# Operand sums of a seven-product matmul moved from VectorE to GpSimd, with the queues of VectorE and ScalarE written in another order

## The chip, the cores and the metric

The kernel runs on one core of a Trainium2 chip. The metric is the device time in microseconds (us) of one execution. Engines are named as in the profile: PE (TensorE matmul), PEld (its weight loads), DVE (VectorE), ACT (ScalarE), POOL (GpSimd) and SP (the queue that issues most DMAs). Each engine works through its own queue in order and stands still where a semaphore that its next instruction waits for has not reached its value.

## The reference: what is computed

The trunk has two layers on an input of 512 tokens by 1024 features in float32. Layer 0 mixes tokens with an SSD scan, layer 1 with causal pooling. Each is followed by the same gated MLP, and this is the part that the change touches:

```python
def conv_ffn(u, w_up, conv_w, conv_b, w_down):
    h = u @ w_up.astype(u.dtype)              # 1024 -> 5632
    h = causal_depthwise_conv(h, conv_w, conv_b)   # width 3
    gate, val = jnp.split(h, 2, axis=-1)
    return (jax.nn.silu(gate) * val) @ w_down.astype(u.dtype)   # 2816 -> 1024

x = x + rms_norm(mix, norm_mix_post[i])
f = conv_ffn(rms_norm(x, norm_ffn_pre[i]), ...)
x = x + rms_norm(f, norm_ffn_post[i])
```

## The kernel before

Every float32 product is made of three fp32r passes. A value is split into a high part (`_hi`, a copy that rounds) and a low part (`_lo`, the value less its high part), and PE adds hi x hi, hi x lo and lo x hi (`three_passes`, lines 342 to 344). Weights come from HBM as slabs of 128x2048 (1 MB) into one of two buffers `raw`. ACT makes `w_hi` (`split_hi`, line 307), DVE makes `w_lo` (`split_lo`, line 312), each into one of two slots. SP issues the load of slab n + 2 once slab n is no longer read (`load`, line 301).

The up-projection of a layer has 22 slabs, worked off in 11 turns (`up_pe`, `up_act`, `up_dve`, index i). A turn takes a gate slab (the even one) and a value slab (the odd one), two blocks of 128 output features each, numbered q = 0 to 3. In turns 0 and 1 all four blocks are plain products of 24 matmuls with 512 columns. From turn `SEVEN0` = 2 to 10 the value slab is worked as a 2x2 block matrix product with seven half-size products instead of eight (`seven_pe`, 84 matmuls with 256 columns). It needs two kinds of operand sums:

- sums of the activations, once a layer: ten steps of 128x1024 (`combos_dve`, line 1221, tile `t_new`), which are then split into `t_hi` (ACT, line 1258) and `t_lo` (DVE, line 1264);
- sums of the quarters of the value slab, in place in `raw`, once a turn: four steps of 128x512 (`weights_sum_dve`, lines 1271 to 1277), which are then split in two halves into the slot that the gate slab has left (`weights_hi_act`, line 1284; `weights_lo_dve`, line 1290).

The seven products are joined on DVE in four steps (`sevens_dve`, lines 1304 to 1311, tile `val`). Then the conv runs: per block ACT does the last tap (`up_tap_act`, line 560) and DVE two more (`up_taps_dve`, line 569 twice), ACT takes SiLU of the gate blocks (`up_silu_act`, line 1342), and DVE multiplies (`up_mul_dve`, line 1384, two a turn). The gate's tap of the next turn waits for these products (semaphore `u_ready`), since the taps lie in `tmp`. The down-projection follows (`down_pe`, PE line 1075), its operand split by `down_hi_act` and `down_lo_dve` (line 1427).

The order of work on each engine is written out by hand, as calls in the block of that engine. PE's turn waits at three places that matter here: for `lo_ready` at the first block of a slab, for `ws_ready` before the products P7 and P5 (first half of the weight sums) and before P6 (second half), and for `t_ready7`, the activation sums, before P4. GpSimd has little to do: constants at the start, twelve additions of squares in the scan, one copy between the layers.

Of the kernel before, what the change touches and what calls it, by code (L numbers as in the profile page):

```python
# [16 lines left out]
def hybrid_trunk(nc, x, ssd_w_in, ssd_conv_w, ssd_conv_b, ssd_dt_bias, ssd_a_log, ssd_d, ssd_norm_w,  # L17
# [29 lines left out]
    UP_SLABS = FB  # L47
# [45 lines left out]
    with ExitStack() as ctx:  # L93
# [1119 lines left out]
            seven_product(pe, P6, summed(1, 1), combo(2)).then_inc(p_done, 1)  # L1213
            seven_product(pe, P3, summed(0, 1), h(1, 1)).then_inc(blk_done, 1)

        def combos_dve(dve, l, last):
            n = [6 * l]

            def step(out, a, b, op, ready=False):
                out = out.rearrange("p (k n) -> p k n", n=HALF)  # L1220
                ins = dve.tensor_tensor(out, a if a is not None else out, b, op)  # L1221
                n[0] += 0 if ready else 1
                ins.then_inc(t_sum if ready else t_step, 1)
                dve.wait_ge(*((t_sum, ready) if ready else (t_step, n[0])))
# [4 lines left out]
            dve.wait_ge(h_ready, 8 * (1 + 2 * l) + 8)  # L1229
            if last:  # L1230
                n[0] += 4
                dve.wait_ge(t_ready7, 4 * l + 1)
                step(t_sums(3), hi(1, 1), hi(0, 1), ALU.subtract)
                step(t_sums(3), None, lo(1, 1), ALU.add)
                step(t_sums(3), None, lo(0, 1), ALU.subtract, 4 * l + 4)
                return
            step(t_sums(1), hi(0, 1), hi(0, 0), ALU.subtract)
            step(t_sums(1), None, lo(0, 1), ALU.add)
            step(t_sums(1), None, lo(0, 0), ALU.subtract, 4 * l + 1)
            step(t_sums(2), hi(1, 1), view(t_sums(1)), ALU.subtract)  # L1240
            step(t_sums(2), None, lo(1, 1), ALU.add, 4 * l + 2)
            step(t_sums(4), view(t_sums(2)), hi(1, 0), ALU.subtract)
            step(t_sums(4), None, lo(1, 0), ALU.subtract, 4 * l + 3)

        T_ORDER = [1, 2, 4, 3]

# [17 lines left out]
                dve.tensor_tensor(combo_view(t_lo, j), t_sums(j), combo_view(t_hi, j).bitcast(F32),  # L1264
                                  ALU.subtract).then_inc(t_ready7, 1)

        def weights_sum_dve(dve, l, i):
            n, t = S_UP[l] + 2 * i + 1, SEVENS * l + i - SEVEN0
            a11, a21, a12, a22 = (quarter(raw[n % 2], m, k) for k in range(2) for m in range(2))
            dve.wait_ge(lo_ready, n + 1)  # L1270
            dve.tensor_tensor(a11, a11, a21, ALU.subtract).then_inc(w_step, 1)
            dve.wait_ge(w_step, 2 * t + 1)
            dve.tensor_tensor(a21, a21, a22, ALU.add).then_inc(w_sum, 1)
            dve.wait_ge(w_sum, 2 * t + 1)
            dve.tensor_tensor(a22, a22, a11, ALU.subtract).then_inc(w_step, 1)
            dve.wait_ge(w_step, 2 * t + 2)
            dve.tensor_tensor(a12, a12, a22, ALU.subtract).then_inc(w_sum, 1)
# [66 lines left out]
        def up_act(act, l, i):  # L1344
            n = S_UP[l] + 2 * i
            base = CB + 2 * FB * l + 4 * i
            if i < SEVEN0:
                for s in range(2):
                    if i:
                        split_hi(act, n + s + 1, (f_done, 4) if l == 0 and i == 1 and s == 0 else (blk_done, base + 2 * s))  # L1350
                    for j in range(2):
                        up_tap_act(act, l, i, 2 * s + j)
                    if s == 0:
                        for j in range(2):
                            up_silu_act(act, l, i, j)
                    if s == 0 and i == SEVEN0 - 1:
                        combos_hi_act(act, l, [3])
# [12 lines left out]
            if i == SEVEN0 + 2:  # L1370
                down_hi_act(act, l, 0)
# [14 lines left out]
        def up_dve(dve, l, i):  # L1386
            n = S_UP[l] + 2 * i
            if i < SEVEN0:
                for s in range(2):
                    if i:  # L1390
                        split_lo(dve, n + s + 1)
                    for j in range(2):
                        up_taps_dve(dve, l, i, 2 * s + j)
                    if s == 0 and i == SEVEN0 - 1:
                        combos_lo_dve(dve, l, [3])
                for j in range(2):
                    up_mul_dve(dve, l, i, j)
                if i == SEVEN0 - 1:
                    split_lo(dve, n + 3)
                    weights_sum_dve(dve, l, i + 1)  # L1400
                return
            if i == SEVEN0 + 3:
                down_lo_dve(dve, l, 0)
            weights_lo_dve(dve, l, i)
            up_taps_dve(dve, l, i, 0)
            up_taps_dve(dve, l, i, 1)
            split_lo(dve, n + 2)
            sevens_dve(dve, l, i)
            if i < UP_SLABS // 2 - 1:
                split_lo(dve, n + 3)  # L1410
                weights_sum_dve(dve, l, i + 1)
# [153 lines left out]
        def _(pool):  # L1565
# [91 lines left out]
        def _(act):  # L1657
# [68 lines left out]
            features_act(act, 1, 2)  # L1726
            features_act(act, 1, 3)

            combos_hi_act(act, 0, range(3))
            up_act(act, 0, 0)  # L1730
            up_act(act, 0, 1)
            for i in range(2, UP_SLABS // 2):
# [49 lines left out]
        def _(dve):  # L1782
# [155 lines left out]
```

## Time and profile before

| | |
|---|---|
| median of 3 runs (lowest, highest) | 1144.31 us (1143.68, 1144.35) |
| the profiled execution: own time | 1143.68 us |
| the profiled execution: span | 1141.8 us |
| mean granted clock of PE | 0.993 of full speed |
| busy share of the span | PE 98%, PEld 85%, DVE 75%, ACT 49%, POOL 3% |
| bytes read from HBM | 118.92 MB |

A row of the timeline gives the start of an instruction (or of several alike in a row, with "x" and their count) from the beginning of the span, how long it took, the engine, the line in the kernel, the operation, and the tiles written and read. In brackets stands the idle time of the engine ahead of it and who ended that. Where several are put together the time is from the start of the first to the end of the last. Neighbours overlap a little: an instruction can start some hundredths of a microsecond before the one ahead of it has ended. The share of busy time says little by itself: DVE has 75% over the whole span, but in the up-projection it is near 90%.

### The profile page before, as it was taken

Reading aid. Unit: us, or ns where it says so; the run is one execution under the profiler, and the core shown is the slowest. Engines: PE = TensorE matmul, PEld = TensorE weight load, DVE = VectorE, ACT = ScalarE, POOL = GpSimd, SP = SyncE. Lnnn points to the kernel's source line nnn. Section 1 sums busy time; section 2 is a strip of 40 time slices with the busy share of each in tenths; the row PEclk is TensorE's granted clock in tenths of the full one; section 3 lists DMA queues with packets and bytes.
Section 4 is the critical chain, followed back from the end, with each engine's and each line's share of the span. In section 5 each row is a group of like instructions: output and inputs, shape, how many; then the busy total and the mean of one; then the engine's idle time right before and its main releaser. Section 6 shows DMA issues by size and latency. Waiting matters only on the chain.

```text
span 1141.8 us, 15391 instructions
## 1 busy us (share of the span) xinstructions
PE 1118.8 (98%) x6378; PEld 971.7 (85%) x6378; DVE 859.4 (75%) x1011; ACT 565.1 (49%) x650; POOL 37.0 (3%) x93
## 2 busy tenths in 40 slices
PE   8999999999999979999999999999799999999998
PEld 7888888888888968899899888899589989988886
DVE  6778889999754886899998532699789999883235
ACT  5667676767533544444444332574444545532323
POOL 6000000000100000000000000000000000000000
PEclk9999999999999989999999999999899999999999
DMA  8244343433234113323324323512222422323321
GB/s 273 75 136 152 123 130 117 138 117 127 73 111 147 50 64 109 112 74 112 110 74 130 113 90 111 166 37 75 92 75 75 132 89 90 133 75 114 108 74 73
DMA packets 85412, 122.06 MB, mean 107 GB/s; under 512 B 4215, under 2 KB 71391, under 8 KB 85344
## 3 DMA queue, kind: packets, MB, share of 16 engines
q1 hardware_dynamic: 85162, 121.02, 31.9%
q8 instruction: 50, 0.82, 0.3%
q14 instruction: 18, 0.15, 0.0%
q10 hardware_dynamic: 182, 0.07, 0.0%
HBM read 118.92 MB, written 2.16 MB: 106 GB/s over the span
## 4 chain that ended last, share of the span: by engine, by line
PE 92%; DVE 5%; DMA 1%; ACT 1%; issue 1%; DVEq 0%; SPq 0%; ACTq 0%
PE bank L1075 27%; PE bank L342 18%; PE bank L344 18%; PE bank L343 18%; PE bank L550 4%; DVE t_new L1221 2%; PE bank L836 1%; DVE w_lo L312 1%; PE bank L788 1%; PE bank L827 1%; DVE tmp L569 1%; PE bank L778 1%; PE bank L466 1%; PE bank L1447 1%; DMA raw<-in_pool_w 0%
## 5 line engine op out<-in xcount | busy, mean ns | idle before, releaser
L342 PE MATMUL bank<-h_hi,w_hi 128*128 128x512 f32 (+1 forms) x856 | 315.9, 369 | 13.6 <-DVE w_lo L312 13.6
L344 PE MATMUL bank<-h_hi,w_lo 128*128 128x512 f32 (+1 forms) x856 | 312.2, 365 | 0.0
L343 PE MATMUL bank<-h_lo,w_hi 128*128 128x512 f32 (+1 forms) x856 | 312.2, 365 | 0.0
L312 DVE TENSOR_TENSOR w_lo<-raw,w_hi 128x2048 fp32r<-128x2048 f32 x90 | 206.0, 2289 | 17.4 <-ACT w_hi L307 16.2
L307 ACT ACTIVATE w_hi<-raw 128x2048 fp32r<-128x2048 f32 x90 | 171.8, 1909 | 58.4 <-PE bank L344 57.3
L342 PEld LDWEIGHTS bank<-h_hi,w_hi 128*128 128x128 f32 x856 | 162.8, 190 | 39.6 <-DVE w_lo L312 14.4
L344 PEld LDWEIGHTS bank<-h_hi,w_lo 128*128 128x128 f32 x856 | 162.6, 190 | 26.3
L343 PEld LDWEIGHTS bank<-h_lo,w_hi 128*128 128x128 f32 x856 | 162.9, 190 | 24.5
L569 DVE SCALAR_TENSOR_TENSOR tmp<-bank,par,tmp 128x511 f32<-128x511 f32 (+1 forms) x176 | 129.2, 746 | 25.5 <-ACT tmp L560 21.8
L1075 PE MATMUL bank<-w_hi,dn_hi 128*128 128x512 f32 x348 | 107.5, 390 | 0.2 <-DVE w_lo L312 0.2
L1075 PE MATMUL bank<-w_hi,dn_lo 128*128 128x512 f32 x348 | 107.3, 389 | 0.0
L1075 PE MATMUL bank<-w_lo,dn_hi 128*128 128x512 f32 x348 | 107.2, 389 | 0.0
L1427 DVE TENSOR_TENSOR dn_lo<-gated,dn_hi 128x1024 fp32r<-128x1024 f32 x22 | 26.9, 1224 | 105.1 <-ACT dn_hi L1423 105.1
L1284 ACT ACTIVATE w_hi<-raw 128x1024 fp32r<-128x1024 f32 x36 | 36.2, 1052 | 135.2 <-PE bank L344 135.2
L1423 ACT ACTIVATE dn_hi<-gated 128x1024 fp32r<-128x1024 f32 x22 | 23.3, 1058 | 137.6 <-PE bank L1075 137.6
L342 PE MATMUL bank<-t_hi,w_hi 128*128 128x256 f32 x288 | 81.6, 283 | 0.0
L344 PE MATMUL bank<-t_hi,w_lo 128*128 128x256 f32 x288 | 81.6, 283 | 0.0
L343 PE MATMUL bank<-t_lo,w_hi 128*128 128x256 f32 x288 | 81.6, 283 | 0.0
L560 ACT ACTIVATE tmp<-bank,par 128x512 f32<-128x512 f32 x76 | 55.9, 768 | 46.3 <-PE bank L344 35.9
L1075 PEld LDWEIGHTS bank<-w_hi,dn_hi 128*128 128x128 f32 x348 | 65.0, 188 | 14.2 <-DVE w_lo L312 1.0
L1075 PEld LDWEIGHTS bank<-w_hi,dn_lo 128*128 128x128 f32 x348 | 65.3, 188 | 13.6
L1075 PEld LDWEIGHTS bank<-w_lo,dn_hi 128*128 128x128 f32 x348 | 65.4, 188 | 13.6
(228 smaller groups left out, 1608.1 us busy)
## 6 DMA issues: line engine op xcount, KB each, us to landing
raw<-in_ffn_w_up SPq DMA_DIRECT2D x44, 1024.0 KB, 5.0
raw<-in_ffn_w_down SPq DMA_DIRECT2D x22, 1024.0 KB, 4.8
raw<-in_ssd_w_in SPq DMA_DIRECT2D x19, 1024.0 KB, 5.2
decay<-ac_dram SPq DMA_DIRECT2D x16, 512.0 KB, 5.3
raw<-in_ssd_w_out SPq DMA_DIRECT2D x8, 1024.0 KB, 4.9
from_start<-ac_dram SPq DMA_DIRECT2D x32, 128.0 KB, 4.4
xres<-in_x SPq DMA_DIRECT2D x4, 512.0 KB, 5.7
result<-xres SPq DMA_DIRECT2D x3, 512.0 KB, 2.6
```

The lines of the kernel that those rows point to most:

```text
L307: act.activation(w_parts(n)[0][:], raw[n % 2][:], ACT.Copy).then_inc(hi_ready, 1)
L312: dve.tensor_tensor(lo[:], raw[n % 2][:], hi[:].bitcast(F32), ALU.subtract).then_inc(lo_ready, 1)
L342: pe.matmul(dst, wh, xh, start=first, stop=False, **kw)
L343: pe.matmul(dst, wh, xl, start=False, stop=False, **kw)
L344: return pe.matmul(dst, wl, xh, start=False, stop=last, **kw)
L550: mm = pe.matmul(bank[:, 2 * s + j, ts], w[:, k, j * P:(j + 1) * P], x[:, k, ts], start=turn == 0 and k == 0, stop=turn == 2 and k == DB - 1)
L560: act.activation(tmp[:, slot, :], source, ACT.Identity, bias=b, scale=w).then_inc(conv_tap, 1)
L569: dve.scalar_tensor_tensor(tmp[:, slot, back:], source[:, 0:T - back], w, tmp[:, slot, back:], ALU.mult, ALU.add).then_inc(conv_part if j ...
L1075: mm = pe.matmul(bank[:, 2 * c + j, :], x[:, cs(c)], w[:, k, j * T:(j + 1) * T], start=start, stop=stop)
L1284: act.activation(w_hi[1 - w_slot(n)][:, part], raw[n % 2][:, part], ACT.Copy).then_inc(ws_hi_ready, 1)
L1423: act.activation(dn_hi[s % 2][:, :, :], gated[:, 2 * s:2 * s + 2, :], ACT.Copy).then_inc(dn_hi_ready, 1)
L1427: dve.tensor_tensor(dn_lo[s % 2][:, :, :], gated[:, 2 * s:2 * s + 2, :], dn_hi[s % 2][:, :, :].bitcast(F32), ALU.subtract).then_inc(dn_rea ...
```

## The change

Four things are done together.

1. The activation sums (`combos_pool`) and the weight sums (`weights_pool`) are issued by GpSimd instead of VectorE, with the same operations, operands and semaphores. On GpSimd's queue stand, per layer, seven steps of activation sums, the last three after `t_ready7` has been raised once, and then the weight sums of turns 2 to 10.
2. The splits of the activation sums (`combos_hi_act`, `combos_lo_dve`) move from ahead of turn 0 into turn 1, two in each half of it.
3. ACT's turn is put in another order: the value taps of the turn before come first, then the split of the value slab; the gate's first tap and its SiLU stand ahead of the weight sums' high parts, its second tap and SiLU behind them and ahead of the split of the next gate slab.
4. DVE's turn: the first gate block's taps stand ahead of the weight sums' low parts, and the value blocks' taps ahead of the split of the next value slab. At the end of layer 0's down-projection the split of the last operand (`down_lo_dve`) stands ahead of `pool_weights_dve` instead of behind it; the first `down_lo_dve` of a layer comes one turn earlier.

```diff
-        def combos_dve(dve, l, last):
+        def combos_pool(pool, l):
...
-                ins = dve.tensor_tensor(out, a if a is not None else out, b, op)
+                ins = pool.tensor_tensor(out, a if a is not None else out, b, op)
...
+            pool.wait_ge(t_ready7, 4 * l + 1)
+            step(t_sums(3), hi(1, 1), hi(0, 1), ALU.subtract)
+            step(t_sums(3), None, lo(1, 1), ALU.add)
+            step(t_sums(3), None, lo(0, 1), ALU.subtract, 4 * l + 4)
...
-        def weights_sum_dve(dve, l, i):
+        def weights_pool(pool, l, i):
             n, t = S_UP[l] + 2 * i + 1, SEVENS * l + i - SEVEN0
...
-            dve.wait_ge(lo_ready, n + 1)
-            dve.tensor_tensor(a11, a11, a21, ALU.subtract).then_inc(w_step, 1)
...
+            pool.wait_ge(lo_ready, n + 1)
+            pool.tensor_tensor(a11, a11, a21, ALU.subtract).then_inc(w_step, 1)
...
-            split_hi(act, n + 1, (blk_done, base))
             if i > SEVEN0:
                 for j in range(2):
                     up_tap_act(act, l, i - 1, 2 + j)
+            split_hi(act, n + 1, (blk_done, base))
+            up_tap_act(act, l, i, 0)
+            up_silu_act(act, l, i, 0)
+            if i == SEVEN0 + 2:
+                down_hi_act(act, l, 0)
             weights_hi_act(act, l, i)
-            up_tap_act(act, l, i, 0)
             up_tap_act(act, l, i, 1)
+            up_silu_act(act, l, i, 1)
             split_hi(act, n + 2, (blk_done, base + 3))
             first_seven_act(act, l, i)
-            up_silu_act(act, l, i, 0)
-            up_silu_act(act, l, i, 1)
...
-            if i == SEVEN0 + 3:
+            up_taps_dve(dve, l, i, 0)
+            if i == SEVEN0 + 2:
                 down_lo_dve(dve, l, 0)
             weights_lo_dve(dve, l, i)
-            up_taps_dve(dve, l, i, 0)
             up_taps_dve(dve, l, i, 1)
             split_lo(dve, n + 2)
             sevens_dve(dve, l, i)
+            for j in range(2):
+                up_taps_dve(dve, l, i, 2 + j)
             if i < UP_SLABS // 2 - 1:
                 split_lo(dve, n + 3)
-                weights_sum_dve(dve, l, i + 1)
-            for j in range(2):
-                up_taps_dve(dve, l, i, 2 + j)
...
+            combos_pool(pool, 0)
+            for i in range(SEVEN0, UP_SLABS // 2):
+                weights_pool(pool, 0, i)
             pool.wait_ge(tr_done, 8 * 2 + 2)
...
-            combos_dve(dve, 0, False)
-            combos_lo_dve(dve, 0, range(3))
-            combos_dve(dve, 0, True)
             up_dve(dve, 0, 0)
...
+            down_lo_dve(dve, 0, DOWN_SLABS - 1)
             pool_weights_dve(dve)
-            down_lo_dve(dve, 0, DOWN_SLABS - 1)
```

What stood in ACT's queue for one turn in the middle of the up-projection before (`w_hi` from 2048 columns is a slab's high part, from 1024 columns that of a weight sum, `tmp<-tmp` is SiLU):

```order
L307 ACTIVATE w_hi<-raw 128x2048 [waits blk_done,slab_in1]
L560 ACTIVATE tmp<-val,par 128x512 [waits u_ready,c_ready] x2
L1284 ACTIVATE w_hi<-raw 128x1024 [waits w_sum,blk_done]
L1284 ACTIVATE w_hi<-raw 128x1024 [waits w_sum]
L560 ACTIVATE tmp<-bank,par 128x512 [waits u_ready,blk_done] x2
L307 ACTIVATE w_hi<-raw 128x2048 [waits blk_done,slab_in0]
L1297 ACTIVATE val<-bank 128x256 [waits conv_done,blk_done]
L1342 ACTIVATE tmp<-tmp 128x512 [waits conv_done] x2
```

And what stands there now for one turn, at the same place:

```order
L560 ACTIVATE tmp<-val,par 128x512 [waits u_ready,c_ready] x2
L307 ACTIVATE w_hi<-raw 128x2048 [waits blk_done,slab_in1]
L560 ACTIVATE tmp<-bank,par 128x512 [waits u_ready,blk_done]
L1339 ACTIVATE tmp<-tmp 128x512 [waits conv_done]
L1281 ACTIVATE w_hi<-raw 128x1024 [waits w_sum,blk_done]
L1281 ACTIVATE w_hi<-raw 128x1024 [waits w_sum]
L560 ACTIVATE tmp<-bank,par 128x512 [waits u_ready,blk_done]
L1339 ACTIVATE tmp<-tmp 128x512 [waits conv_done]
L307 ACTIVATE w_hi<-raw 128x2048 [waits blk_done,slab_in0]
L1294 ACTIVATE val<-bank 128x256 [waits conv_done,blk_done]
```

The first gate tap and its SiLU have moved ahead of the weight sums' high parts, and both SiLUs ahead of the next gate slab's split, each with a wait for DVE (`conv_done`). DVE's queue for one turn before, from the split of the value slab on:

```order
L312 TENSOR_TENSOR w_lo<-raw,w_hi 128x2048 [waits hi_ready]
L1271 TENSOR_TENSOR raw<-raw 128x4x128 [waits lo_ready]
L1273 TENSOR_TENSOR raw<-raw 128x4x128 [waits w_step]
L1275 TENSOR_TENSOR raw<-raw 128x4x128 [waits w_sum]
L1277 TENSOR_TENSOR raw<-raw 128x4x128 [waits w_step]
L569 SCALAR_TENSOR_TENSOR tmp<-val,par,tmp 128x511 [waits conv_tap]
L569 SCALAR_TENSOR_TENSOR tmp<-val,par,tmp 128x510 [waits conv_part]
L569 SCALAR_TENSOR_TENSOR tmp<-val,par,tmp 128x511 [waits conv_tap]
L569 SCALAR_TENSOR_TENSOR tmp<-val,par,tmp 128x510 [waits conv_part]
L1384 TENSOR_TENSOR gated<-tmp 128x512 [waits conv_done,gate_silu] x2
L1290 TENSOR_TENSOR w_lo<-raw,w_hi 128x1024 [waits ws_hi_ready] x2
```

And in the changed kernel, from the end of the joining of the products on:

```order
L1308 TENSOR_TENSOR val<-val,bank 128x2x256 [waits c_step]
L569 SCALAR_TENSOR_TENSOR tmp<-val,par,tmp 128x511 [waits conv_tap]
L569 SCALAR_TENSOR_TENSOR tmp<-val,par,tmp 128x510 [waits conv_part]
L569 SCALAR_TENSOR_TENSOR tmp<-val,par,tmp 128x511 [waits conv_tap]
L569 SCALAR_TENSOR_TENSOR tmp<-val,par,tmp 128x510 [waits conv_part]
L312 TENSOR_TENSOR w_lo<-raw,w_hi 128x2048 [waits hi_ready]
L1381 TENSOR_TENSOR gated<-tmp 128x512 [waits conv_done,gate_silu] x2
L569 SCALAR_TENSOR_TENSOR tmp<-bank,par,tmp 128x511 [waits conv_tap]
L569 SCALAR_TENSOR_TENSOR tmp<-bank,par,tmp 128x510 [waits conv_part]
L1287 TENSOR_TENSOR w_lo<-raw,w_hi 128x1024 [waits ws_hi_ready] x2
L569 SCALAR_TENSOR_TENSOR tmp<-bank,par,tmp 128x511 [waits conv_tap]
```

The four sums have left the queue, the value slab's split stands behind the value taps, and the first gate block's taps stand ahead of the weight sums' low parts.

## Rows read from the trace of the kernel before

**Rows 1.** The head of the page: span, and busy time of each engine.
```profile
span 1141.8 us, 15391 instructions
PE 1118.8 (98%) x6378; PEld 971.7 (85%) x6378; DVE 859.4 (75%) x1011; ACT 565.1 (49%) x650; POOL 37.0 (3%) x93
```
**Rows 2.** Waits of PE: total us, times, the longest.
```profile
PE bank L342 <- DVE w_lo L312: 13.6, 2, 7.4
```
**Rows 3.** Timeline of PE around the first of these waits.
```profile
423.91 0.80 PE L342 MATMUL bank<-h_hi,w_hi 128*128 128x512 f32 x1 [6.23 <-DVE w_lo L312]
```
**Rows 4.** Stretches right behind both waits: engines' busy time, granted clock, DMA.
```profile
424.00:430.00 6.00, 6.00 (x16) 4.74 (x17) 3.90 (x5) 3.85 (x4) 0.00 (x0) 0.57 0.86 307
815.00:822.00 7.00, 7.00 (x24) 5.66 (x25) 4.71 (x6) 4.02 (x4) 0.00 (x0) 0.77 0.64 227
```
**Rows 5.** Timeline of PE: first matmul of turn 3, and of turn 4.
```profile
458.31 0.40 PE L342 MATMUL bank<-h_hi,w_hi 128*128 128x512 f32 x1
479.29 0.40 PE L342 MATMUL bank<-h_hi,w_hi 128*128 128x512 f32 x1
```
**Rows 6.** Timeline of DVE in turn 3.
```profile
458.58 0.69 DVE L1307 TENSOR_TENSOR val<-val,bank 128x512 f32<-128x512 f32 x1 [0.75 <-PE bank L344]
460.52 2.29 DVE L312 TENSOR_TENSOR w_lo<-raw,w_hi 128x2048 fp32r<-128x2048 f32 x1
462.85 0.69 DVE L1271 TENSOR_TENSOR raw<-raw 128x512 f32<-128x512 f32 x1
465.63 2.98 DVE L569 SCALAR_TENSOR_TENSOR tmp<-val,par,tmp 128x511 f32<-128x511 f32 x4
468.52 1.29 DVE L1384 TENSOR_TENSOR gated<-tmp 128x512 f32<-128x512 f32 x2
470.51 2.36 DVE L1290 TENSOR_TENSOR w_lo<-raw,w_hi 128x1024 fp32r<-128x1024 f32 x2 [0.69 <-ACT w_hi L1284]
472.79 2.97 DVE L569 SCALAR_TENSOR_TENSOR tmp<-bank,par,tmp 128x511 f32<-128x511 f32 x4
```
**Rows 7.** Timeline of ACT in turn 3.
```profile
458.57 1.92 ACT L307 ACTIVATE w_hi<-raw 128x2048 fp32r<-128x2048 f32 x1 [2.54 <-PE bank L344]
460.48 1.52 ACT L560 ACTIVATE tmp<-val,par 128x512 f32<-128x512 f32 x2
469.42 2.01 ACT L1284 ACTIVATE w_hi<-raw 128x1024 fp32r<-128x1024 f32 x2 [7.41 <-PE bank L344]
475.87 1.14 ACT L1342 ACTIVATE tmp<-tmp 128x512 f32<-128x512 f32 x2
```
**Rows 8.** GpSimd's additions of squares: least, median and longest, in ns.
```profile
L897 POOL TENSOR_TENSOR sq_sum<-sq_sum,sq x12: 1287/1302/2606, 105.3 to 297.9; 128x512 f32<-128x512 f32 x12
```
**Rows 9.** Timeline of POOL and of DVE where the two overlap in the scan.
```profile
297.87 2.61 POOL L897 TENSOR_TENSOR sq_sum<-sq_sum,sq 128x512 f32<-128x512 f32 x1 [5.90 <-ACT sq L891]
...
297.04 2.28 DVE L312 TENSOR_TENSOR w_lo<-raw,w_hi 128x2048 fp32r<-128x2048 f32 x1
...
120.81 1.29 POOL L897 TENSOR_TENSOR sq_sum<-sq_sum,sq 128x512 f32<-128x512 f32 x1 [14.21 <-ACT sq L891]
...
121.83 1.36 DVE L946 TENSOR_TENSOR decay<-a_cum,decay 128x1024 f32<-128x1024 f32 x1
```
**Rows 10.** Timeline of POOL at the start: a small sum.
```profile
3.44 0.25 POOL L1585 TENSOR_TENSOR fold<-fold,ident 128x32 f32<-128x32 f32 x1
```
**Rows 11.** Timeline of DVE: the last split ahead of the activation sums.
```profile
394.95 2.28 DVE L312 TENSOR_TENSOR w_lo<-raw,w_hi 128x2048 fp32r<-128x2048 f32 x1
```
**Rows 12.** Timeline of DVE and ACT at the end of layer 0's down-projection.
```profile
724.23 2.29 DVE L1472 TENSOR_TENSOR raw<-raw,pool_scale_b 128x2048 f32<-128x2048 f32 x1 [5.56 <-DMA raw<-in_pool_w]
726.44 1.22 DVE L1427 TENSOR_TENSOR dn_lo<-gated,dn_hi 128x1024 fp32r<-128x1024 f32 x1
...
724.36 1.06 ACT L1423 ACTIVATE dn_hi<-gated 128x1024 fp32r<-128x1024 f32 x1 [8.01 <-PE bank L1075]
```
**Rows 13.** The slab loads: time from issue to landing.
```profile
DMA to landing us min/median/max: 4.7/5.0/9.1
```

More of the change, by code:

```diff
@@ L1220, in step @@
                 out = out.rearrange("p (k n) -> p k n", n=HALF)
-                ins = dve.tensor_tensor(out, a if a is not None else out, b, op)
+                ins = pool.tensor_tensor(out, a if a is not None else out, b, op)
                 n[0] += 0 if ready else 1
                 ins.then_inc(t_sum if ready else t_step, 1)
-                dve.wait_ge(*((t_sum, ready) if ready else (t_step, n[0])))
+                pool.wait_ge(*((t_sum, ready) if ready else (t_step, n[0])))
             hi = lambda k, half: h_part(h_hi, k, half).bitcast(F32)
@@ L1228, in combos_dve @@
             view = lambda ap: ap.rearrange("p (k n) -> p k n", n=HALF)
[L1229 to L1236, printed above, removed]
+            pool.wait_ge(h_ready, 8 * (1 + 2 * l) + 8)
             step(t_sums(1), hi(0, 1), hi(0, 0), ALU.subtract)
@@ L1265, in combos_lo_dve @@
                                   ALU.subtract).then_inc(t_ready7, 1)
-        def weights_sum_dve(dve, l, i):
+        def weights_pool(pool, l, i):
             n, t = S_UP[l] + 2 * i + 1, SEVENS * l + i - SEVEN0
             a11, a21, a12, a22 = (quarter(raw[n % 2], m, k) for k in range(2) for m in range(2))
-            dve.wait_ge(lo_ready, n + 1)
-            dve.tensor_tensor(a11, a11, a21, ALU.subtract).then_inc(w_step, 1)
[L1272 to L1277, printed above, removed]
+            pool.wait_ge(lo_ready, n + 1)
+            pool.tensor_tensor(a11, a11, a21, ALU.subtract).then_inc(w_step, 1)
+            pool.wait_ge(w_step, 2 * t + 1)
+            pool.tensor_tensor(a21, a21, a22, ALU.add).then_inc(w_sum, 1)
+            pool.wait_ge(w_sum, 2 * t + 1)
+            pool.tensor_tensor(a22, a22, a11, ALU.subtract).then_inc(w_step, 1)
+            pool.wait_ge(w_step, 2 * t + 2)
+            pool.tensor_tensor(a12, a12, a22, ALU.subtract).then_inc(w_sum, 1)
         def weights_hi_act(act, l, i):
@@ L1355, in up_act @@
                             up_silu_act(act, l, i, j)
-                    if s == 0 and i == SEVEN0 - 1:
-                        combos_hi_act(act, l, [3])
+                    if i == SEVEN0 - 1:
+                        combos_hi_act(act, l, range(2 * s, 2 * s + 2))
                 return
-            split_hi(act, n + 1, (blk_done, base))
             if i > SEVEN0:
@@ L1394, in up_dve @@
                     if s == 0 and i == SEVEN0 - 1:
-                        combos_lo_dve(dve, l, [3])
+                        combos_lo_dve(dve, l, range(2))
                 for j in range(2):
@@ L1398, in up_dve @@
                 if i == SEVEN0 - 1:
+                    combos_lo_dve(dve, l, range(2, 4))
                     split_lo(dve, n + 3)
-                    weights_sum_dve(dve, l, i + 1)
                 return
-            if i == SEVEN0 + 3:
+            up_taps_dve(dve, l, i, 0)
+            if i == SEVEN0 + 2:
                 down_lo_dve(dve, l, 0)
             weights_lo_dve(dve, l, i)
-            up_taps_dve(dve, l, i, 0)
             up_taps_dve(dve, l, i, 1)
@@ L1603, in _ @@
                     add_squares_pool(pool, p)
+            combos_pool(pool, 0)
+            for i in range(SEVEN0, UP_SLABS // 2):
+                weights_pool(pool, 0, i)
             pool.wait_ge(tr_done, 8 * 2 + 2)
             pool.tensor_copy(win_main[:, :, 0:EDGE], win_edge[:, :, :]).then_inc(win_ready, 1)
+            combos_pool(pool, 1)
+            for i in range(SEVEN0, UP_SLABS // 2):
+                weights_pool(pool, 1, i)
         @block.tensor
@@ L1727, in _ @@
             features_act(act, 1, 3)
-            combos_hi_act(act, 0, range(3))
             up_act(act, 0, 0)
@@ L1767, in _ @@
             split_hi(act, S_UP[1] + 2)
-            combos_hi_act(act, 1, range(3))
             up_act(act, 1, 0)
@@ L1901, in _ @@
             split_lo(dve, S_UP[1] + 2)
-            combos_dve(dve, 1, False)
-            combos_lo_dve(dve, 1, range(3))
-            combos_dve(dve, 1, True)
             up_dve(dve, 1, 0)
```

3 lines of the change are left out of this document (removed).

## The prediction

> **What bounds the kernel now.** I read the head of the page first: PE is busy for 1118.8 of 1141.8 us [rows 1], so only what makes PE wait, or makes it stop waiting, can move the time by much. The waits of PE come next: 13.6 us of them, in two pieces, both for a low part that DVE makes [rows 2]. The timeline puts the first at 423.91 us, after 6.23 us of idling [rows 3]; the other, of 7.4 us, is in layer 1 [rows 2]. Both lie in turn 1 of an up-projection: DVE first works through ten steps of activation sums and their splits and reaches the split of a slab too late. Behind each wait the granted clock is 0.57 over 6 us and 0.77 over 7 us [rows 4]. Full speed is 2.4 GHz and the lower level 1.2 GHz, so the shares stand for 6 x 0.43 x 2 = 5.2 and 7 x 0.23 x 2 = 3.2 us at the lower level, and half of that is lost: 2.6 and 1.6 us. The two waits cost 13.6 + 4.2 = 17.8 us in all. That is the most that the change can win.
>
> Then the turn in the middle. PE begins turn 3 at 458.31 and turn 4 at 479.29, 20.98 us, without a wait [rows 5]. On DVE the turn is nearly full too: two slab splits (2 x 2.29), four weight sums (4 x 0.69), eight tap steps (2.98 + 2.97), two products (1.29), two half splits (2.36) [rows 6] and the joining of the products, about 20 us in all. This stretch has no slack to speak of on either engine, and the order of ACT and DVE in it is what the change rewrites in 18 turns.
>
> **The two waits.** With the activation sums gone from DVE, its taps and its slab split in turn 1 come some 12 us earlier. The 13.6 us of waiting and the 4.2 us of clock go: -17.8 us. What is late next I take up under the entry.
>
> **What a sum costs on GpSimd.** An addition of 128x512 takes 1.29 to 1.30 us [rows 8], 1.9 times DVE's 0.69 [rows 6]. One of 32 columns takes 0.25 [rows 10], so a column costs (1.29 - 0.25) / 480 = 2.17 ns and a step of 1024 columns 2.40 us (an estimate; doubling the 512 gives 2.58 as the other end). The quarters in `raw` are four rows of 128 columns instead of 512 in a row; I take 1.29 for them too, and keep the longest undisturbed row, some 1.4 us, as the other end.
>
> **The two engines hold each other up.** At 297.87 GpSimd's addition takes 2.61 us instead of 1.29. DVE had begun a slab split, which reads two SBUF tiles, at 297.04, and it ended at 299.32; GpSimd's 1.29 us fit exactly behind that [rows 9]. The other way round, a DVE step with two SBUF operands that starts at 121.83 while GpSimd works until 122.10 takes 1.36 [rows 9] instead of the 1.22 of such a step [rows 12], so it got going about 0.14 us before GpSimd's end. So I let each wait for the other whenever both read SBUF and DVE reads it twice: slab splits, half splits, products, value taps. Gate taps and the joining read PSUM and stay free. The Trainium skill says the same on the page SBUF — State Buffer, Who interferes with whom: the shared pair is an exclusive lock, a DVE instruction with two SBUF inputs contends with a GpSimd one that reads SBUF, and the later one blocks fully. By that rule the step called "block" below is in the sum; by a mere sharing of bandwidth it would be gone.
>
> **The new turn, as a ring.** In the changed order every link waits for the one ahead, from one split of a gate slab on DVE to the next. Starts and durations are from DVE's and ACT's timelines [rows 6, 7], handovers included (0.04 us each):
> - slab split 2.20 (2.29 less the overlap with the next instruction), four joining steps 2.62 (0.72 + 0.72 + 0.46 + 0.72, from 458.58 to the tap at 460.48 for the last three): 4.82
> - ACT's first value tap 0.81, DVE's four value tap steps 2.89 (465.63 to 468.52): 8.52
> - the value slab's split, now behind them, 2.20: 10.72
> - first product 0.61. GpSimd, released by that split, takes the pair next; block 1.29 - 0.13 = 1.16; second product 0.73: 13.22
> - ACT's gate tap, which waits for that product (`u_ready`), 0.81; DVE's taps 1.57; SiLU 0.53: 16.13
> - ACT's high part of the weight sums until DVE starts 1.09 (469.42 to 470.51), two low parts 2.28 (to 472.79): 19.50
> - DVE's taps for the second gate block 1.57, SiLU 0.53, ACT's split of the next gate slab 1.95 (458.57 to 460.52): 23.55
>
> GpSimd's own branch (0.61, four sums of 1.29 + 0.07, half a microsecond for the second product in between: 6.6) reaches ACT's second high part within 0.3 us of the ring's 6.4, and hardly adds. In the old order the ring was open: high parts and gate slab split did not wait for a SiLU, nor the value slab's split for taps. Now 23.55 is more than PE's 20.98, and PE waits 2.57 us a turn, partly for `ws_ready` ahead of P7, partly for `lo_ready` at the turn's start. Turns 3 to 10 are eight a layer, sixteen in all: 16 x 2.57 = 41.1 us.
>
> **The entry.** GpSimd starts its steps when the split at 394.95 lets the pair go, at 397.2 [rows 11]. Seven steps of 2.40 + 0.07 take it to 414.7, with the second product of turn 0 blocked until then. The slab split behind it ends at about 417.4, when PE needs it (it stopped 6.23 us ahead of 423.91 [rows 3], at 417.7): nothing or half a microsecond lost. The last three steps wait for a split half done, run from about 424 to 433.5 and block slab splits and products of turn 1; the weight sums of turn 2 follow at 439.6, some 0.5 us late for each of PE's two waits; then the first pass through the ring leaves the gate slab's split about 3.4 us behind PE. Together 0.5 + 0.4 + 0.6 + 3.4 = 4.9 us a layer: +9.8, and 2 us for a lower clock behind the longest of these waits (half of what was lost before [rows 4], since the ring hides part).
>
> **The end of layer 0.** The last operand's split waited behind `pool_weights_dve`. Now it starts after ACT's high part (724.36 + 1.06 [rows 12]) and the scaling begins at 726.6 instead of 724.23. The last slab's split moves from 727.6 to 728.8, ahead of PE: +1.2 us. Loads of value slabs are issued later, since `raw` is released only after GpSimd's sums and the low parts. Between that release and the next use lie 1.57 + 0.53 + 1.95 + 2.2 + 2.6 + 1.5 = 10.4 us of ring, against 5.0 for a load, 9.1 at worst [rows 13]: nothing. SP's queue has nothing else behind them in these turns.
>
> **The sum** for the profiled execution, 1143.7 us of its own time: -17.8 + 41.1 + 9.8 + 2 + 1.2 = +36.3, so 1180 us. The median of the runs is 0.6 above that execution, which changes nothing at this size: 1180 us.
>
> **The rivals.**
> - *No blocking.* If the pair is shared at little cost, the block of 1.16 goes, but GpSimd's branch (four sums, 5.5) then sets ACT's second high part: ring 2.20 + 2.62 + 0.81 + 2.89 + 2.20 + 5.5 + 1.09 + 1.15 + 1.57 + 0.53 + 1.95 = 22.5, PE waits 1.5 a turn. -17.8 + 24 + 1.2 + about 4 for the entry = +11: 1155 us. Against it stand both overlaps above [rows 9].
> - *Slower sums, or a falling clock.* If the strided quarters take 1.45 us and the 1024-column steps 2.58, the branch of GpSimd grows by 0.65 and the block by 0.16 a turn, and the entry by 2 us a layer: +10 to +17, 1190 to 1197. If PE's waits of 1 to 3 us in every turn bring the lower clock, as the 6 us waits did [rows 4], up to 2.6 us a wait are lost, of which a PE that isn't the bound hides a good part: another +5 to +10. No row shows the clock behind waits of this length. Together up to 1205.
> - *The ring doesn't close: faster.* If ACT's gate tap found its product done and the two SiLUs came out of slack, so that a turn needs 20.98 or less, only the gain of the two waits and the 1.2 of the end are left: 1143.7 - 16.6 = 1127 us. It decides at 20.98: the ring would have to be 2.57 shorter than worked out. DVE is relieved of 2.8 us of sums a turn, which speaks for it. But that work was not in a chain with the SiLUs, and the value slab's split, which releases GpSimd, now stands behind four taps.
> - *Gain and loss cancel*: it would take a ring of 22 us at most, 1.0 x 16 = 17; within 0.2% of before (2.3 us, about what a measurement of this kernel can tell from no change).
>
> **Chances.** Forecast (1168 to 1188) 0.62; slower sums or clock (1188 to 1210) 0.20; no blocking or part of it (1150 to 1168) 0.12; cancelled 0.02; faster 0.04. The range of 8 in 10 leaves out both faster cases and the ends: 1158 to 1203. Slower by over 0.2%: 0.94, within 0.2%: 0.02, faster: 0.04.
>
> **What would show it.** PE's long waits of 6 and 7 us in turn 1 are gone and its busy time hardly changes; instead PE waits about twice a turn, some 1 us for the low part of the weight sums and 1.5 for the slab's. The start of a turn recurs every 23.5 us instead of 20.98. GpSimd's sums take 1.3 us in the median and longer where a DVE split is under way, and products on DVE take up to 1.9 instead of 0.69. The second gate SiLU stands right ahead of the gate slab's high part. The forecast is wrong if turns stay at 21 us, or if the added time is found outside the two up-projections.

## The result, and the profile after

| | before | changed |
|---|---|---|
| median of 4 runs (lowest, highest) | 1144.33 us (1143.68, 1144.86) | 1180.24 us (1179.94, 1180.51) |
| ratio, 95% interval | | 1.0314 [1.0297, 1.0332] |
| span of the profiled execution | 1141.8 us | 1178.5 us |

The change makes the kernel 3.1% slower. The head of the changed kernel's page answers to [rows 1]: busy time and its share, instruction count.

```profile
span 1178.5 us, 15389 instructions
## 1 busy us (share of the span) xinstructions
PE 1129.7 (96%) x6378; PEld 973.9 (83%) x6378; DVE 820.2 (70%) x919; ACT 566.0 (48%) x650; POOL 202.9 (17%) x185
...
PE 67%; DVE 19%; issue 7%; ACT 5%; POOL 1%; DMA 0%; DVEq 0%; ACTq 0%; SPq 0%; POOLq 0%
```

DVE's busy time fell by 39 us and GpSimd's rose by 166. That is less than the work that left DVE: 92 steps, which took 74 us there (20 of 1.23 us, 72 of 0.69). The difference is time in which DVE now stands blocked, which counts as busy, as shown below. The last line is the chain that ended last: PE's share of it is 67% where it was 92% before, and DVE's has gone from 5% to 19%. So an engine that got less to do became part of the bound. PE's waits (total us, times, the longest) say where, and answer to [rows 2]:

```profile
PE bank L342 <- DVE w_lo L312: 22.7, 15, 3.1
PE bank L342 <- DVE w_lo L1287: 12.9, 18, 1.8
PE bank L1075 <- DVE w_lo L312: 4.2, 3, 1.4
```

Two waits of 6 and 7 us have become 36 short ones. The first line is PE at the start of a turn, the second at the product P7 (low part of the weight sums; in turn 2 once at P6 as well), the third at the end of each up-projection and once at the end of layer 0. Their places are in PE's timeline; the start of a wait's matmul marks the turn:

```profile
454.26 0.80 PE L342 MATMUL bank<-h_hi,w_hi 128*128 128x512 f32 x1 [3.10 <-DVE w_lo L312]
477.82 0.50 PE L342 MATMUL bank<-h_hi,w_hi 128*128 128x512 f32 x1 [0.79 <-DVE w_lo L312]
495.14 0.38 PE L342 MATMUL bank<-t_hi,w_hi 128*128 128x256 f32 x1 [1.84 <-DVE w_lo L1287]
502.52 0.50 PE L342 MATMUL bank<-h_hi,w_hi 128*128 128x512 f32 x1 [1.36 <-DVE w_lo L312]
518.70 0.39 PE L342 MATMUL bank<-t_hi,w_hi 128*128 128x256 f32 x1 [0.70 <-DVE w_lo L1287]
526.07 0.50 PE L342 MATMUL bank<-h_hi,w_hi 128*128 128x512 f32 x1 [1.36 <-DVE w_lo L312]
...
643.84 0.73 PE L1075 MATMUL bank<-w_hi,dn_hi 128*128 128x512 f32 x2 [1.36 <-DVE w_lo L312]
```

From 502.52 to 526.07 lie 23.55 us, where [rows 5] had 20.98. The turn from 477.82 to 502.52 is longer, 24.70; I come back to it. One whole turn on DVE, to be held against [rows 6]:

```profile
547.28 2.29 DVE L312 TENSOR_TENSOR w_lo<-raw,w_hi 128x2048 fp32r<-128x2048 f32 x1 [2.50 <-ACT w_hi L307]
549.49 0.68 DVE L1301 TENSOR_TENSOR val<-val,bank 128x512 f32<-128x512 f32 x1
...
552.96 2.98 DVE L569 SCALAR_TENSOR_TENSOR tmp<-val,par,tmp 128x511 f32<-128x511 f32 x4 [0.89 <-ACT tmp L560]
555.86 2.29 DVE L312 TENSOR_TENSOR w_lo<-raw,w_hi 128x2048 fp32r<-128x2048 f32 x1
558.06 2.38 DVE L1381 TENSOR_TENSOR gated<-tmp 128x512 f32<-128x512 f32 x2
561.35 1.53 DVE L569 SCALAR_TENSOR_TENSOR tmp<-bank,par,tmp 128x511 f32<-128x511 f32 x2 [0.91 <-ACT tmp L560]
564.53 2.36 DVE L1287 TENSOR_TENSOR w_lo<-raw,w_hi 128x1024 fp32r<-128x1024 f32 x2 [1.65 <-ACT w_hi L1281]
566.81 1.53 DVE L569 SCALAR_TENSOR_TENSOR tmp<-bank,par,tmp 128x511 f32<-128x511 f32 x2
570.84 2.29 DVE L312 TENSOR_TENSOR w_lo<-raw,w_hi 128x2048 fp32r<-128x2048 f32 x1 [2.50 <-ACT w_hi L307]
```

No row waits for PE. Each idle stretch is ended by ACT, and ACT in turn waits for DVE:

```profile
560.54 0.78 ACT L560 ACTIVATE tmp<-bank,par 128x512 f32<-128x512 f32 x1 [5.10 <-DVE gated L1381]
562.92 0.63 ACT L1339 ACTIVATE tmp<-tmp 128x512 f32<-128x512 f32 x1 [1.60 <-DVE tmp L569]
563.45 1.99 ACT L1281 ACTIVATE w_hi<-raw 128x1024 fp32r<-128x1024 f32 x2
...
568.37 0.63 ACT L1339 ACTIVATE tmp<-tmp 128x512 f32<-128x512 f32 x1 [2.25 <-DVE tmp L569]
568.90 1.90 ACT L307 ACTIVATE w_hi<-raw 128x2048 fp32r<-128x2048 f32 x1
```

That is the ring, a chain of waits that leads from an instruction back to itself one turn later: two engines that are each idle for a quarter of the turn or more, and hand one piece of work to and fro. The two products of DVE take 2.38 us in place of 1.29, because GpSimd is in between:

```profile
558.22 1.67 POOL L1268 TENSOR_TENSOR raw<-raw 128x512 f32<-128x512 f32 x1 [17.42 <-DVE w_lo L312]
559.97 1.62 POOL L1270 TENSOR_TENSOR raw<-raw 128x512 f32<-128x512 f32 x1
...
563.05 1.30 POOL L1274 TENSOR_TENSOR raw<-raw 128x512 f32<-128x512 f32 x1
```

The first two sums carry their wait for DVE's products inside their duration (1.67 and 1.62 instead of 1.30). A blocked instruction is not shown as idle before it but as a long one.

### The profile page after: what moved, and what is told of

It is laid out like the page before. It is cut to its first block, busy times and chain, and to the rows that moved or that the text cites. A ratio compares the mean times of both kernels' runs of the same rounds, so it can differ in the third digit from the quotient of the medians.

```text
span 1178.5 us, 15389 instructions
## 1 busy us (share of the span) xinstructions
PE 1129.7 (96%) x6378; PEld 973.9 (83%) x6378; DVE 820.2 (70%) x919; ACT 566.0 (48%) x650; POOL 202.9 (17%) x185
## 3 DMA queue, kind: packets, MB, share of 16 engines
HBM read 118.92 MB, written 2.16 MB: 103 GB/s over the span
## 4 chain that ended last, share of the span: by engine, by line
PE 67%; DVE 19%; issue 7%; ACT 5%; POOL 1%; DMA 0%; DVEq 0%; ACTq 0%; SPq 0%; POOLq 0%
PE bank L1075 27%; PE bank L342 9%; PE bank L344 9%; PE bank L343 9%; DVE tmp L569 7%; PE bank L550 6%; DVE gated L1381 3%; DVE w_lo L312 3%; ACT tmp L560 2%; DVE w_lo L1287 2%; PE bank L836 1%; ACT w_hi L1281 1%; ACT w_hi L307 1%; PE bank L788 1%; PE bank L827 1%
## 5 line engine op out<-in xcount | busy, mean ns | idle before, releaser
L312 DVE TENSOR_TENSOR w_lo<-raw,w_hi 128x2048 fp32r<-128x2048 f32 x90 | 210.9, 2343 | 60.8 <-ACT w_hi L307 60.8
L1075 PE MATMUL bank<-w_hi,dn_hi 128*128 128x512 f32 x348 | 107.7, 391 | 4.2 <-DVE w_lo L312 4.2
L1075 PE MATMUL bank<-w_lo,dn_hi 128*128 128x512 f32 x348 | 107.2, 389 | 0.0
L1075 PE MATMUL bank<-w_hi,dn_lo 128*128 128x512 f32 x348 | 107.1, 389 | 0.0
L342 PE MATMUL bank<-t_hi,w_hi 128*128 128x256 f32 x288 | 84.0, 292 | 12.9 <-DVE w_lo L1287 12.9
L1075 PEld LDWEIGHTS bank<-w_hi,dn_hi 128*128 128x128 f32 x348 | 64.8, 188 | 18.6 <-DVE w_lo L312 5.5
L1268 POOL TENSOR_TENSOR raw<-raw 128x512 f32<-128x512 f32 x18 | 29.4, 1632 | 292.2 <-DVE w_lo L312 292.2
L1075 PEld LDWEIGHTS bank<-w_lo,dn_hi 128*128 128x128 f32 x348 | 65.3, 188 | 13.7
L1075 PEld LDWEIGHTS bank<-w_hi,dn_lo 128*128 128x128 f32 x348 | 65.3, 188 | 13.7
```

The source lines that it names most:

```text
L312: dve.tensor_tensor(lo[:], raw[n % 2][:], hi[:].bitcast(F32), ALU.subtract).then_inc(lo_ready, 1)
L342: pe.matmul(dst, wh, xh, start=first, stop=False, **kw)
L1075: mm = pe.matmul(bank[:, 2 * c + j, :], x[:, cs(c)], w[:, k, j * T:(j + 1) * T], start=start, stop=stop)
L1268: pool.tensor_tensor(a11, a11, a21, ALU.subtract).then_inc(w_step, 1)
```

## The experiments

Two theories stood against each other. Mine: the order of the two queues closes a ring of 23.55 us, and GpSimd has only a block of 1.16 us in it. The rival: the sums got slower and block DVE, and that is the cost, whatever the order.

### One link taken out

```diff
             up_tap_act(act, l, i, 1)
-            up_silu_act(act, l, i, 1)
             split_hi(act, n + 2, (blk_done, base + 3))
             first_seven_act(act, l, i)
+            up_silu_act(act, l, i, 1)
```

> The changed kernel with one call moved: in ACT's turn the SiLU of the second gate block stands behind the split of the next gate slab and the copy of P1, no longer ahead of them. All sums stay on GpSimd. Theory (the turn is a ring of 23.55 us, closed by the order of the queues): without this link the split no longer waits for the taps of the second gate block (1.57 + 0.53 us go out of the ring), the ring gets shorter than PE's 20.98 us, the waits of PE in the middle turns vanish and the time comes back to about before: 1140 to 1148 us. Rival (the cost is GpSimd's slow sums and the blocking, whatever the order): the sums take as long as before and the time stays near 1180 us. Between the two: if a turn still takes 22 us, 1160.

Measured: 1146.04 us, ratio to before 1.0018 [1.0008, 1.0027]. One call in another place, with every sum still on GpSimd and the products still blocked, wins back 34 us. DVE in a middle turn of this kernel:

```profile
526.19 2.38 DVE L1381 TENSOR_TENSOR gated<-tmp 128x512 f32<-128x512 f32 x2
...
534.94 1.53 DVE L569 SCALAR_TENSOR_TENSOR tmp<-bank,par,tmp 128x511 f32<-128x511 f32 x2
536.38 2.28 DVE L312 TENSOR_TENSOR w_lo<-raw,w_hi 128x2048 fp32r<-128x2048 f32 x1
538.62 0.69 DVE L1301 TENSOR_TENSOR val<-val,bank 128x512 f32<-128x512 f32 x1
540.07 0.69 DVE L1304 TENSOR_TENSOR val<-val,bank 128x512 f32<-128x512 f32 x1 [0.75 <-PE bank L344]
```

The slab's split follows the taps at once instead of 2.50 us later, and the last row waits for PE again, as in [rows 6]. The block is there (2.38), so alone it does not make the turn of 23.55. PE still waits 11.4 us in all for the weight sums' low part, since the gate tap and its SiLU stand ahead of them: a middle turn takes 21.73 us, 0.75 more than PE's 20.98.

### The old turns, the new engines

ACT's and DVE's turns 2 to 10 are written as in the kernel before; the sums stay on GpSimd. The cut shows DVE's part; ACT's is put back in the same way.

```diff
-            up_taps_dve(dve, l, i, 0)
-            if i == SEVEN0 + 2:
+            if i == SEVEN0 + 3:
                 down_lo_dve(dve, l, 0)
             weights_lo_dve(dve, l, i)
+            up_taps_dve(dve, l, i, 0)
             up_taps_dve(dve, l, i, 1)
             split_lo(dve, n + 2)
             sevens_dve(dve, l, i)
-            for j in range(2):
-                up_taps_dve(dve, l, i, 2 + j)
             if i < UP_SLABS // 2 - 1:
                 split_lo(dve, n + 3)
+            for j in range(2):
+                up_taps_dve(dve, l, i, 2 + j)
```

> The changed kernel with ACT's and DVE's turns 2 to 10 in the order of the kernel before; both kinds of sums stay on GpSimd, the activation sums' splits stay in turn 1. Theory (order is the loss, not the engine): turns are near 21 us again, part of the 17.8 us of waits in turn 1 is won, part of it lost to DVE steps that GpSimd blocks: 1138 to 1146 us. Rival (moving the sums is what costs, through 1.3 us instead of 0.69 a step and the blocking): well above before, 1160 to 1180.

Measured: 1136.59 us, ratio 0.9935 [0.9920, 0.9950]: a little below the range, and faster than before. In the up-projections PE's list of waits has nothing behind the start of turn 3, and turns 3 to 10 take 20.98 to 21.10 us, but for one of 22.72 behind a wait of 1.95 us. Yet DVE's four value taps take 5.84 us instead of 2.98, blocked by GpSimd's sums:

```profile
499.76 5.84 DVE L569 SCALAR_TENSOR_TENSOR tmp<-val,par,tmp 128x511 f32<-128x511 f32 x4
505.53 2.37 DVE L1381 TENSOR_TENSOR gated<-tmp 128x512 f32<-128x512 f32 x2
```

So the blocking is larger here than in the changed kernel (3.9 us a turn on these two rows against 1.1) and costs next to nothing in these turns, because no later step is close behind. What a loss of time on DVE is worth depends on the order of the queues.

### The new turns, weight sums on DVE

```diff
             if i < UP_SLABS // 2 - 1:
                 split_lo(dve, n + 3)
+                weights_sum_dve(dve, l, i + 1)
```

> The changed kernel with its new order of turns, but the weight sums issued by DVE again, right behind the value slab's split; only the activation sums are on GpSimd. Theory: the new ring is closed by order, and four sums of 0.69 (2.8 us, 2.9 with handovers) now lie in it in place of the block of 1.16: a turn of 25.3 to 26, 16 x 2 = +30 to +40 against the changed kernel, 1205 to 1222 us. Rival (the blocking and the slow sums of GpSimd make the ring): taking the weight sums off GpSimd makes it faster than 1180, towards 1150.

Measured: 1208.78 us, ratio 1.0566 [1.0548, 1.0584]. The sign is that of the ring: without any sum of weights on GpSimd, and with 1.28 us for the two products, the kernel is 29 us slower still. A turn is now 25.36 us (the value slab's split starts at 563.33 and again at 588.69):

```profile
563.33 2.28 DVE L312 TENSOR_TENSOR w_lo<-raw,w_hi 128x2048 fp32r<-128x2048 f32 x1
565.65 0.69 DVE L1268 TENSOR_TENSOR raw<-raw 128x512 f32<-128x512 f32 x1
...
568.43 1.28 DVE L1381 TENSOR_TENSOR gated<-tmp 128x512 f32<-128x512 f32 x2
...
588.69 2.28 DVE L312 TENSOR_TENSOR w_lo<-raw,w_hi 128x2048 fp32r<-128x2048 f32 x1
```

From 565.65 to 568.43 the sums take 2.78 us of DVE's time inside the ring, where the block took some 1.1. Within the new order GpSimd is the better place for them. That answers the rival as it was put, "whatever the order". What the block adds to the new order is measured below with smaller sums.

### The activation sums alone

The kernel before, with `combos_pool` on GpSimd and the splits of these sums in turn 1; all else as it was.

```diff
-            combos_dve(dve, 0, False)
-            combos_lo_dve(dve, 0, range(3))
-            combos_dve(dve, 0, True)
             up_dve(dve, 0, 0)
...
+            combos_pool(pool, 0)
             pool.wait_ge(tr_done, 8 * 2 + 2)
```

> Only the first part of the change: the activation sums on GpSimd and their splits in turn 1. The order of turns 2 to 10, the weight sums on DVE and the end of layer 0 as in the kernel before. Theory: the two waits of 13.6 us and the 4.2 us of lower clock behind them go, and nothing closes a ring in the turns, whose 20.98 us PE sets; at the entry up to 1 us a layer stays. 1144.3 - 17.8 + 1 = 1125 to 1130 us. Rival (GpSimd's ten steps a layer, blocking DVE's splits and products of turns 0 and 1, cost as much at the entry as they did in the changed kernel, 4.9 us a layer): 1136 us.

Measured: 1126.62 us, ratio 0.9849 [0.9834, 0.9863], the fastest of all. PE's waits are start-up and small change:

```profile
PE bank L484 <- POOLq L1577: 2.3, 1, 2.3
...
PE bank L1075 <- DVE w_lo L312: 0.3, 1, 0.3
```

It gains 17.6 us on the kernel before, and 16.9 between the two profiled spans. Turns 1 and 2 show where: 51.70 us in layer 0 and 51.96 in layer 1 before, 43.29 and 43.48 here. Without any wait they would take about 42.74 (an estimate: 96 matmuls 0.227 us apart, and a turn of 20.98). So the two waits and their clock had cost 18.2 us, and 1.3 of entry are left. GpSimd's steps are as slow and DVE as blocked as in the changed kernel (a slab split of turn 1 takes 4.01 us instead of 2.28), and it hardly matters here.

The kernel with the old turns above differs from this one by the weight sums on GpSimd and by the end of layer 0, and takes 10.0 us more: some 6 of them in turns 1 and 2, 1.7 in the turn of 22.72, and 1.1 at the end of layer 0. So in the old order the weight sums are better left on DVE, and in the new one they are better on GpSimd. In neither place do they win anything against this kernel.

### The long turn, and the end of layer 0

The first moves the first operand split of the down-projection out of ACT's and DVE's ring in turn 4:

```diff
-            if i == SEVEN0 + 2:
-                down_hi_act(act, l, 0)
             weights_hi_act(act, l, i)
...
             first_seven_act(act, l, i)
+            if i == SEVEN0 + 2:
+                down_hi_act(act, l, 0)
...
-            if i == SEVEN0 + 2:
+            if i == SEVEN0 + 3:
                 down_lo_dve(dve, l, 0)
```

> The changed kernel with the first operand split of the down-projection out of the ring of turn 4: ACT's high part stands behind the copy of P1 in turn 4, DVE's low part in turn 5. In the trace of the changed kernel turn 4 takes 24.70 us instead of 23.55, once a layer, a term that the prediction did not have. Theory: the 1.15 us come from this split, and go: 2 x 1.15 = 2.3 us, 1178 us. Rival (the 24.70 come from the lower clock behind the 3.1 us wait two turns earlier): no change, 1180 us.

Measured: 1179.42 us, ratio 1.0311 [1.0296, 1.0327], 0.8 below the changed kernel where 2.3 were expected. Turn 4 is now 23.56 us, so the cause was the right one, but turn 5 has grown to 24.23. GpSimd and ACT there:

```profile
515.05 2.16 POOL L1274 TENSOR_TENSOR raw<-raw 128x512 f32<-128x512 f32 x1
...
517.24 1.06 ACT L1281 ACTIVATE w_hi<-raw 128x1024 fp32r<-128x1024 f32 x1 [0.74 <-POOL raw L1274]
```

The step of DVE that I put into an idle stretch reads two SBUF tiles. It held up GpSimd's fourth sum (2.16 instead of 1.30), and with it the second high part. A gap of DVE next to a working GpSimd is not free.

The second puts `pool_weights_dve` ahead of the last operand split again:

```diff
-            down_lo_dve(dve, 0, DOWN_SLABS - 1)
             pool_weights_dve(dve)
+            down_lo_dve(dve, 0, DOWN_SLABS - 1)
```

> The changed kernel with the last operand split of layer 0's down-projection behind pool_weights_dve again, as in the kernel before. Theory: the wait of PE of 1.4 us at the last slab goes: 1.2 to 1.5 us less, 1178.9 us. Rival (PE's wait there only takes the place of a later one, for the scaled slab or the norm): within 0.3 us of 1180.2.

Measured: 1178.99 us, ratio 1.0307 [1.0291, 1.0322], 1.25 below the changed kernel. The two are from different sets of runs and their intervals overlap, so the size rests on the traces: PE's waits at L1075 are 2.9 us here against 4.2, and from the start of layer 0's down-projection to PE's next matmul on `h_hi` it takes 128.50 us against 129.75.

### Smaller sums

Three quarters of each weight sum are left out, so the result is not the reference's; the order of the work is unchanged.

```diff
-            a11, a21, a12, a22 = (quarter(raw[n % 2], m, k) for k in range(2) for m in range(2))
+            a11, a21, a12, a22 = (quarter(raw[n % 2], m, k)[:, :, 0:32] for k in range(2) for m in range(2))
```

> The changed kernel with GpSimd's weight sums taken over the first 32 of every 128 columns only, so a step takes about 0.46 instead of 1.3 us; the rest of each quarter goes unsummed into the products. The order is unchanged. Theory (ring with a block of 1.16 in it): the block shrinks to about 0.33 and the branch of GpSimd has slack, the ring is 22.7 us: 16 x 0.8 = -13 to -17, 1160 to 1167 us. Rival (two sums of two engines don't block each other, the second product is slow for another reason): the products stay at 2.38 us for two and the time stays at 1180.

Measured: 1160.38 us, ratio 1.0145 [1.0129, 1.0160]. The block follows the size of the sum:

```profile
517.94 2.29 DVE L312 TENSOR_TENSOR w_lo<-raw,w_hi 128x2048 fp32r<-128x2048 f32 x1 [2.50 <-ACT w_hi L307]
...
528.71 1.56 DVE L1381 TENSOR_TENSOR gated<-tmp 128x512 f32<-128x512 f32 x2
...
540.67 2.29 DVE L312 TENSOR_TENSOR w_lo<-raw,w_hi 128x2048 fp32r<-128x2048 f32 x1 [2.50 <-ACT w_hi L307]
```

Two products take 1.56 us, and the gate slab's split recurs after 540.67 - 517.94 = 22.73 us. 16 turns of 0.82 less are 13 us; 20 came. The rest lies in turns 1 and 2, which take 44.25 and 44.45 us instead of 47.57 and 47.80, 6.7 us in the two layers; turn 4 gives the same 0.83 as the others. So within the new order the size of the sums is worth 20 us, more than half of the loss, and yet weight sums nearly three times as fast leave the kernel 1.5% slower than before. The order and the block add up; neither alone is the whole loss.

### The activation sums back on DVE

`combos_dve` and the splits stand ahead of turn 0 again, while the weight sums stay on GpSimd and the turns in the new order.

> The changed kernel with the activation sums and their splits back on DVE ahead of turn 0, as in the kernel before; the weight sums stay on GpSimd, the new order of turns stays. Theory: PE's two waits of 6 to 7 us in turn 1 return with their clock (17.8 us), the entry of 4.9 us a layer mostly goes, and the ring is unchanged: about +8 to +12, 1188 to 1192 us. Rival (the entry is the ring's first pass and stays whatever starts it): the full 17.8, 1198 us.

Measured: 1188.69 us, ratio 1.0390 [1.0373, 1.0407]. So within the changed kernel the move of the activation sums gained 8.5 us, of the 17.6 that it gains alone. The rest is the entry into the ring: here turns 1 and 2 take 51.46 and 52.28 us, about what they took before, as PE's long waits in turn 1 hide it.

## Why the prediction was right

The median came out at the forecast, and the sum holds term by term, but for two errors of about 2 us that offset each other: the ring was put 2.3 too low, and the lower clock 2 too high. That the total fits this closely is luck in this part.

| term | forecast | from the traces |
|---|---|---|
| two waits and their clock | -17.8 | -18.2 (51.70 and 51.96 us before for turns 1 and 2, less 42.74 each) |
| ring, 16 turns | +41.1 | +43.4 (189.58 and 189.54 us for eight turns, less 8 x 20.98 each) |
| entry, two layers | +9.8 | +9.9 (47.57 and 47.80 us for turns 1 and 2, less 42.74 each) |
| lower clock | +2 | 0 |
| end of layer 0 | +1.2 | +1.2 (PE's wait there 1.4 instead of 0.2) |
| sum | +36.3 | +36.3; the spans differ by 36.7 |

The ring of 23.55 us was worked out link by link, and the trace has 23.54 to 23.56 in every turn but one a layer. The estimate for a GpSimd step of 1024 columns, 2.40, was measured at 2.39 to 2.43 where undisturbed, and the strided quarters take the 1.30 of dense rows.

**The step that failed: every middle turn taken as equal.** Turn 4 takes 24.70. I named the first `down_lo_dve` in the change and gave it no place in the ring. In the new order ACT's high part (0.95) stands between the SiLU and the weight sums' high parts, and DVE's low part (1.14) ahead of their low parts. The second runs while ACT makes the first high part of the sums, so only one of the two counts:

```profile
491.65 1.04 ACT L1419 ACTIVATE dn_hi<-gated 128x1024 fp32r<-128x1024 f32 x1
...
492.73 1.23 DVE L1423 TENSOR_TENSOR dn_lo<-gated,dn_hi 128x1024 fp32r<-128x1024 f32 x1 [1.65 <-ACT dn_hi L1419]
493.87 2.35 DVE L1287 TENSOR_TENSOR w_lo<-raw,w_hi 128x1024 fp32r<-128x1024 f32 x2
```

That is 1.15 a layer, 2.3 us, and explains the 43.4.

**The term that was not there: the lower clock.** The clock does fall behind the 3.1 us waits, in both layers (these are stretches of the changed kernel; the columns are those of [rows 4], the clock is the third from the end):

```profile
450.00:460.00 10.00, 6.90 (x28) 5.55 (x27) 7.03 (x9) 5.41 (x6) 0.00 (x0) 0.83 0.55 188
...
860.00:870.00 10.00, 6.90 (x25) 5.38 (x23) 8.01 (x10) 4.50 (x5) 0.00 (x0) 0.83 0.45 152
```

But the turn that holds it, from 454.26 to 477.82, takes 23.56 like the others. PE ran slower and waited less for it (0.79 instead of 1.36 at the next turn's start, and not at all for P7). I had set half of the earlier loss; in these turns, which the ring sets, it is nothing, as it fits into the wait.

**A sign that was wrong.** PE's busy time was said to hardly change; it rose by 10.9 us, from 1118.8 to 1129.7. The last section takes this up.

**The blocking** was rightly read from single rows of the scan [rows 9], though the addition of 2.61 us there leaves 1.16 behind the split's end and not the full 1.29; the sum uses 1.16. The Trainium skill says on the page SBUF — State Buffer, Who interferes with whom, that a DVE instruction with two SBUF inputs and a GpSimd one that reads SBUF exclude each other. By that rule the trace agrees: a slab split of 2.29 us became 4.01, two products of 1.29 became 5.21 behind two steps of 2.40 and 2.72, while gate taps, which read PSUM, took 1.53 for two beside a running sum. But the blocking is not the whole cause of the loss: in the ring it is 1.1 us of the 2.57 a turn. The prediction had put it in as one link among sixteen, and the trace bears that weight out.

Of the rivals, *no blocking* was wrong by the rows above. *Slower sums* was wrong: they were as fast as assumed. *A falling clock* in every turn did not come. *Faster* was the one with a true core: one part of the change alone does gain 17.6 us, and the new turns with the weight sums on GpSimd give back three times as much.

## What to carry to other kernels

Taking work off a busy engine helps only if the queues stay open: before reordering, follow the waits once round the loop, from an instruction back to itself in the next turn, and compare the sum with what the bounding engine needs for a turn. Two engines that are both idle for a good part of a turn can still set its length, and one call in another place (here a SiLU behind a split instead of ahead of it) can be worth more than a whole engine's relief. When a change has several parts, run each alone: here one part gains 1.5% and the others turn it into a loss of 3.1%.

## What the hardware showed that I had not expected

PE's clock tolerated more than I had feared. With waits of 0.7 and 1.4 us in every turn of 23.55 us the granted clock of the changed kernel is 1.00 in the middle of the up-projection (the first line). In the kernel with the weight sums on DVE, where PE waits some 2.5 us in one piece each turn, it is 0.92 over 50 us and 0.97 over the next 50 (the other two):

```profile
550.00:600.00 50.00, 45.93 (x278) 40.78 (x277) 36.70 (x40) 20.80 (x24) 11.78 (x8) 1.00 0.30 99
...
500.00:550.00 50.00, 45.21 (x260) 40.93 (x260) 36.66 (x44) 19.98 (x22) 0.00 (x0) 0.92 0.25 85
550.00:600.00 50.00, 44.10 (x264) 39.60 (x263) 37.36 (x44) 19.29 (x23) 0.00 (x0) 0.97 0.26 85
```

Nor does the length of a wait alone tell what follows. In the changed kernel PE waits 1.84 us in turn 4 of layer 0, and the clock stays at 1.00 over the next 7 us; it waits 1.83 us at the same place in layer 1, and the clock is 0.77 over the next 7.5 us:

```profile
904.14 0.39 PE L342 MATMUL bank<-t_hi,w_hi 128*128 128x256 f32 x1 [1.83 <-DVE w_lo L1287]
...
905.20 0.41 PE L342 MATMUL bank<-t_hi,w_hi 128*128 128x256 f32 x1
```

From here the matmuls follow each other 0.21 us apart instead of 0.12. That takes the place of the wait of 1.36 us that every later turn has at its start: turn 5 of layer 1 begins without one. The turn takes 24.69 us, as in layer 0 (24.70). The kernel with the old turns, where PE sets the turn, shows the same from the other side: behind a wait of 1.95 us in each layer, turn 3 takes 21.09 us in layer 0 and 22.72 in layer 1. Why one wait is followed by a lower clock and its twin is not stays open.

And a wait that the list gives as 0.65 us costs more than that. The matmul behind it starts 0.93 us after the last one ahead of it, where 0.12 is the rhythm, so 0.81 are lost, and the next one comes 0.10 late besides. The three lines of waits add up to 39.8 us, and the table's losses to 54.5 (43.4 + 9.9 + 1.2). At 0.26 for each of the 36 waits this extra makes 9.4 of the 14.7 us between them, and the three stretches at the lower clock about 5 (an estimate from the distances of the matmuls in them). It is also why PE's busy time rose: much of what PE loses behind a wait is shown as busy time, and not as a wait.
